# Bidirectional hybrid encoder layer: partial GLU groups, a third gate kept on chip, own rows projected by 256 columns, weights loaded piece by piece

### What does this kernel compute?

```python
h = rms_norm(h_stream, g_mix_pre[l])
proj = h @ w_in[l]                                     # (B, L, IN_COLS)
u_s, x_c, b_c, c_c, gl_s, gl_c = jnp.split(proj, splits, axis=-1)
# branch S: bidirectional S5 + GELU + GLU
y_s = s5_bidirectional(u_s, ...)                       # two scans along the sequence
y_s = jax.nn.gelu(y_s)
y_s = y_s * jax.nn.sigmoid(y_s @ w_glu[l] + b_glu[l])  # 1024 x 1024
y_s = y_s @ w_s_up[l]                                  # 1024 -> 2048
# branch C
v = centred_dwconv3(c_c * x_c, conv_w[l], conv_b[l])
y_c = (b_c * v) @ w_c_up[l]
merged = jax.nn.sigmoid(gl_s + gb_s) * y_s + jax.nn.sigmoid(gl_c + gb_c) * y_c
h_stream = h_stream + rms_norm(merged @ w_o[l], g_mix_post[l])
```

### What was edited?

- The GLU's matmul groups sum over eight blocks of features. Six of the sixteen groups are now issued with the first seven blocks ahead of the rest, each in a PSUM bank of its own, and the eighth block's matmul is added later. The other ten are issued whole.
- Gate 4 of branch S is computed in stage D and kept in SBUF, instead of in stage M. To make room the ring of y_c tiles shrinks from 7 to 5.
- Own rows 512 to 1023 are projected in two groups of 256 columns (after the sixth and the eighth of the tiles behind the first) instead of one of 512 columns.
- The GLU weights come in four pieces instead of two, each held back until a gate's store, and the pieces of the output weights are held back in another way. The first piece of the u weights waits for the fourth tile of x instead of the second.
- The store and load of the last scan block use other DMA queues, two more tiles share the first pair of normalised-row buffers, and the scheduler's model takes 0 instead of 0.08 us between dependent TensorE operations.

```diff
-HELD = (0, 2)
-LATE = (4, 6, 8, 10, 12, 14)
+HELD = (0, 2, 4)
+LATE = (6, 8, 10, 12, 14)
...
-                lat = 0.08 if self.ops[u].eng == e else 0.25
+                lat = 0.25 if self.ops[u].eng != e else 0.0 if e == "pe" else 0.08
...
-    slot_of = lambda i: i % 2 if i < 12 else (2, 3, 0, 1)[i % 4]
+    slot_of = lambda i: i % 2 if i < 14 else (0, 1, 2, 3)[i % 4]
...
-    def uproj(src, keys, blk, far):
+    def uproj(src, keys, j0, nj, far):
...
-            S.mms([(pb[:, 0:512], wus[:, m, k, :], src[:, k, :], k == 0, k == 15, 512) for k in range(16)],
+            w = 128 * nj
+            S.mms([(pb[:, 0:w], wus[:, m, k, :], src[:, k, :], k == 0, k == 15, w) for k in range(16)],
...
-        if i in (3, 8):
-            blk = 0 if i == 3 else 1
-            uproj(hT[:, :, 512 * blk:512 * blk + 512], [("hT", t, h) for t in range(4 * blk, 4 * blk + 4) for h in range(2)], blk, 0)
+        if i in (3, 6, 8):
+            j0, nj = {3: (0, 4), 6: (4, 2), 8: (6, 2)}[i]
+            uproj(hT[:, :, 128 * j0:128 * (j0 + nj)], [("hT", t, h) for t in range(j0, j0 + nj) for h in range(2)], j0, nj, 0)
...
-        S.dma("pool", flat(wus[:, m, :, :]), w_in[m], 1048576, "wus%d" % m, reads=[("xin1" if m == 0 else "xin3", 0)], writes=[("wus", m)])
+        S.dma("pool", flat(wus[:, m, :, :]), w_in[m], 1048576, "wus%d" % m, reads=[("xin3", 0)], writes=[("wus", m)])
...
-        S.dma("sp", g_d[b], flat(go[:]), 262144, gk, reads=[gk], writes=[("g_d", b)])
+        S.dma("act" if b == 7 else "sp", g_d[b], flat(go[:]), 262144, gk, reads=[gk], writes=[("g_d", b)])
...
-    for kq in range(2):
-        S.dma("pool", flat(wgl[:, 4 * kq:4 * kq + 4, :]), w_glu[:, 4096 * kq:4096 * kq + 4096], 2097152, "wgl%d" % kq, writes=[("wgl", kq)])
+    for kq in range(4):
+        S.dma("pool", flat(wgl[:, 2 * kq:2 * kq + 2, :]), w_glu[:, 2048 * kq:2048 * kq + 2048], 1048576, "wgl%d" % kq,
+              reads=[("gs_d", EARLY[kq + 1], 0)], writes=[("wgl", kq)])
...
-            S.dma("sp" if b < 7 or g8 % 2 else "act", gT[16 * g8:16 * g8 + 16, b, :, :], src, 32768, "gT%d" % b, reads=[("g_d", b)], writes=[("gT", b, g8)])
+            q = "sp" if b < 7 else ("sp", "act", "pool")[g8 % 3]
+            S.dma(q, gT[16 * g8:16 * g8 + 16, b, :, :], src, 32768, "gT%d%s" % (b, q), reads=[("g_d", b)], writes=[("gT", b, g8)])
...
+    def glu(m, blk, pb, pk, ks):
+        S.mms([(pb[:], wgl[:, k, 128 * m:128 * m + 128], gT2[:, k, 512 * blk:512 * blk + 512], k == 0, k == 7, 512) for k in ks],
+              WK + [("gT", k, g8) for k in ks for g8 in range(8)], [pk])
+
+    first = {}
+    for q, i in enumerate((4, 5, 6, 7, 0, 1)):
+        first[q] = (ps[i], ("ps", i))
+        glu(q // 2, q % 2, *first[q], range(7))
     for m in range(8):
         for blk in range(2):
-            pb, pk = bank("all")
-            S.mms([(pb[:], wgl[:, k, 128 * m:128 * m + 128], gT2[:, k, 512 * blk:512 * blk + 512], k == 0, k == 7, 512) for k in range(8)],
-                  [("wgl", 0), ("wgl", 1)] + GK, [pk])
+            if 2 * m + blk in first:
+                pb, pk = first[2 * m + blk]
+                glu(m, blk, pb, pk, (7,))
+            else:
+                pb, pk = bank("all")
+                glu(m, blk, pb, pk, range(8))
...
-            yi = (2 * m + blk) % 7
+            yi = (2 * m + blk) % 5
...
-            after = ([], [("g3", kq, 0)], [("mgd", 5 + kq, 0)], [("mgd", 10 + kq, 0)])[nb]
+            after = ([("gs_d", EARLY[5 + min(kq, 1)], 1)], [("g3", kq, 0)], [("mgd", 8 + kq, 0)], [("mgd", 12 + kq, 0)])[nb]
```

More of the change, by code:

```diff
@@ L413, in uproj @@
             pb, pk = bank("a")
-            S.mms([(pb[:, 0:512], wus[:, m, k, :], src[:, k, :], k == 0, k == 15, 512) for k in range(16)],
+            w = 128 * nj
+            S.mms([(pb[:, 0:w], wus[:, m, k, :], src[:, k, :], k == 0, k == 15, w) for k in range(16)],
                   [("wus", m)] + keys, [pk])
-            S.act(ubuf[:, m, 4 * blk:4 * blk + 4, off:off + 128], pb[:].rearrange("p (j n) -> p j n", j=4), AF.Copy, 512,
-                  [pk], [("ubuf", m, blk)])
-            if blk == 1:
+            S.act(ubuf[:, m, j0:j0 + nj, off:off + 128], pb[:, 0:w].rearrange("p (j n) -> p j n", j=nj), AF.Copy, w,
+                  [pk], [("ubuf", m, j0 // 2 + q) for q in range(nj // 2)])
+            if j0 + nj == 8:
                 uout(m, far)
     def uout(m, far):
-        S.dma("act", u_d[far, m], flat(ubuf[:, m, :, :]), 266240, "uo%d%d" % (far, m), reads=[("ubuf", m, 0), ("ubuf", m, 1), ("ubuf", m, 2)],
+        S.dma("act", u_d[far, m], flat(ubuf[:, m, :, :]), 266240, "uo%d%d" % (far, m), reads=[("ubuf", m, q) for q in range(5)],
               writes=[("u_d", m, far)])
@@ L427, in uedge_copy @@
         dst = mk(ubuf[:], [[1040, 8], [130, 8], [1, 2]], off=128 * far)
-        S.copy(dst, src, 128, ["uedge"], [("ubuf", m, 2) for m in range(8)])
+        S.copy(dst, src, 128, ["uedge"], [("ubuf", m, 4) for m in range(8)])
     def stage_a(i):
@@ L448, in stage_a @@
         if i in (12, 16):
-            uproj(hTf[:, :, :], [("hTf", t, h) for t in range(4) for h in range(2)], (i - 12) // 4, 1)
+            uproj(hTf[:, :, :], [("hTf", t, h) for t in range(4) for h in range(2)], i - 12, 4, 1)
     norm(0)
@@ L818, in _program @@
             S.dma("sp", gs_d[m][:, cs], kt[:], 262144, kk, reads=[kk], writes=[("gs_d", m, blk)], lag=2.0)
-    HOLD = [S.tile("hold%d" % i, [128, 512], F32, 65728 + 2048 * i) for i in range(4)]
+    HOLD = [S.tile("hold%d" % i, [128, 512], F32, 65728 + 2048 * i if i < 4 else 207040 + 2048 * (i - 4)) for i in range(6)]
     for h, m in enumerate(HELD):
@@ L837, in _program @@
             src = g_d[b].rearrange("(i c) (g n) -> g c i n", i=8, g=8)[g8]
-            S.dma("sp" if b < 7 or g8 % 2 else "act", gT[16 * g8:16 * g8 + 16, b, :, :], src, 32768, "gT%d" % b, reads=[("g_d", b)], writes=[("gT", b, g8)])
+            q = "sp" if b < 7 else ("sp", "act", "pool")[g8 % 3]
+            S.dma(q, gT[16 * g8:16 * g8 + 16, b, :, :], src, 32768, "gT%d%s" % (b, q), reads=[("g_d", b)], writes=[("gT", b, g8)])
     GK = [("gT", b, g8) for b in range(8) for g8 in range(8)]
     g3 = S.tile("g3", [128, 8, NTOK], BF16, 180416)
-    YR = [S.tile("yr%d" % i, [128, 512], F32, 196800 + 2048 * i) for i in range(7)]
+    YR = [S.tile("yr%d" % i, [128, 512], F32, 196800 + 2048 * i) for i in range(5)]
     WS = [S.tile("ws%d" % i, [128, 8, 128], BF16, 35904 + 2048 * i) for i in range(5)]
@@ L847, in _program @@
     gT2 = gT[:].rearrange("p b i n -> p b (i n)")
+    WK = [("wgl", kq) for kq in range(4)]
+    def glu(m, blk, pb, pk, ks):
[5 more added lines that the diff above has]
+        glu(q // 2, q % 2, *first[q], range(7))
     for m in range(8):
         for blk in range(2):
-            pb, pk = bank("all")
-            S.mms([(pb[:], wgl[:, k, 128 * m:128 * m + 128], gT2[:, k, 512 * blk:512 * blk + 512], k == 0, k == 7, 512) for k in range(8)],
-                  [("wgl", 0), ("wgl", 1)] + GK, [pk])
+            if 2 * m + blk in first:
[4 more added lines that the diff above has]
+                glu(m, blk, pb, pk, range(8))
             ti = (2 * m + blk) % 4
```

### What does the profiler show before the change?

One profiled execution on the slowest core, in us unless ns is written; L12 is line 12 of the kernel. 1 busy time (PEld: TensorE's weight loads), 2 busy tenths in 40 slices (PEclk: granted clock), 3 DMA queues, 4 the chain that ended last, 5 costly groups with the idle time before them and its releaser, 6 DMA issues.

```text
span 1867.5 us, 24863 instructions; the slowest of 8 cores (1852.5 to 1867.5 us)
## 1 busy us (share of the span) xinstructions
PE 1755.3 (94%) x9452; PEld 837.4 (45%) x9616; DVE 701.5 (38%) x820; ACT 491.9 (26%) x938; POOL 115.4 (6%) x222
## 2 busy tenths in 40 slices
PE   4799999999997959989999999999999999999997
PEld 2444555544443424434444444444444444444443
DVE  3674898978774724334531110111011100101024
ACT  4633756455645511013430000000000000101010
POOL 0000000000001001100000000000000000000000
PEclk9899999999998979999999999999999999999999
DMA  9662445456659767992554445554646431343446
GB/s 244 195 171 58 75 80 91 75 107 131 130 103 180 158 131 160 219 214 91 180 137 84 82 77 102 87 99 79 110 72 110 75 71 39 69 87 65 91 139 225
DMA packets 87445, 219.04 MB, mean 117 GB/s; under 512 B 34304, under 2 KB 34816, under 8 KB 80512
## 3 DMA queue, kind: packets, MB, share of 16 engines
q0 software_dynamic: 31392, 121.65, 38.8%
q1 hardware_dynamic: 52768, 90.88, 15.8%
q10 hardware_dynamic: 3168, 4.92, 0.7%
HBM read 303.32 MB, written 35.72 MB: 182 GB/s over the span
## 4 chain that ended last, share of the span: by engine, by line
PE 87%; DMA 5%; issue 2%; ACT 2%; DVE 2%; SPq 0%; ACTq 0%; DVEq 0%; POOLq 0%
PE ps L219 87%; DMA xin<-xseq 2%; DMA wr<-w_in 2%; DVE xs L244 1%; ACT xs L235 1%; PE ps L225 1%; DMA gT<-g_d 0%; DMA xr<-xseq 0%; DMA g_d<-go 0%; SPq L213 0%; ACT Xt L235 0%; ACTq L213 0%; DVE Pt L255 0%; DVE xg L244 0%; DVE os L244 0%
## 5 line engine op out<-in xcount | busy, mean ns | idle before, releaser
L219 PE MATMUL ps<-hN,wf 128*128 128x512 bf16 x2759 | 604.9, 379 | 3.0
L219 PEld LDWEIGHTS ps<-hN,wf 128*128 128x128 bf16 x2816 | 275.5, 98 | 331.8
L219 PE MATMUL ps<-hT,wr 128*128 128x512 bf16 (+1 forms) x1823 | 357.8, 351 | 19.2 <-DMA wr<-w_in 10.5
L219 PE MATMUL ps<-wfo,agr 128*128 128x512 bf16 x1380 | 302.6, 379 | 1.5
L241 DVE TENSOR_TENSOR agr<-ps,sgt 128x512 bf16<-128x512 f32 x88 | 60.9, 692 | 535.8 <-PE ps L219 535.8
L219 PEld LDWEIGHTS ps<-hT,wr 128*128 128x128 bf16 x1856 | 175.8, 97 | 184.0 <-issue 26.5
L219 PEld LDWEIGHTS ps<-wfo,agr 128*128 128x128 bf16 x1408 | 137.8, 98 | 166.1
L235 ACT ACTIVATE sgt<-ps 128x512 f32<-128x512 f32 x88 | 52.5, 597 | 535.1 <-PE ps L219 535.0
L219 PE MATMUL ps<-wo,mgd 128*128 128x512 bf16 x501 | 114.6, 389 | 6.2 <-DVE mgd L244 5.1
L241 DVE TENSOR_TENSOR facc<-ps,gp2a 128x512 f32<-128x512 f32 x24 | 16.6, 692 | 212.2 <-ACT sqj L235 151.4
L235 ACT ACTIVATE sqj<-ps 128x512 bf16<-128x512 f32 x32 | 19.1, 596 | 270.1 <-PE ps L219 268.4
(11 more groups left out here) (135 smaller groups left out, 1366.5 us busy)
## 6 DMA issues: line engine op xcount, KB each, us to landing
wf<-w_ffn_in POOLq DMA_DIRECT2D x88, 512.0 KB, 5.1
wr<-w_in POOLq DMA_DIRECT2D x50, 512.0 KB, 6.4
wfo<-w_ffn_out POOLq DMA_DIRECT2D x16, 1408.0 KB, 10.2
xin<-xseq SPq DMA_DIRECT2D x16, 1024.0 KB, 9.9
yc_d<-ys SPq DMA_DIRECT2D x32, 256.0 KB, 3.5
wo<-w_o POOLq DMA_DIRECT2D x16, 512.0 KB, 11.5
yr<-yc_d SPq DMA_DIRECT2D x32, 256.0 KB, 21.0
xr<-xseq SPq DMA_DIRECT2D x8, 1024.0 KB, 6.1
```

Source lines behind the costliest of these rows:

```text
L219: return lambda e: e.matmul(o, lhsT=l, rhs=r, start=st, stop=sp)
```

### How long did it take before?

| what | us |
|---|---|
| time, median of 3 runs | 1868.5 (1866.42 to 1872.94) |
| the profiled execution's own time | 1868.57 |
| span of its slowest core (core 6) | 1867.5 |
| spans of its eight cores | 1852.5 to 1867.5 |
| TensorE busy in that span | 1755.3 (94%) |
| VectorE busy | 701.5 (38%) |
| ScalarE busy | 491.9 (26%) |

### What happened to the run time?

Change in run time: -1.2%.

The changed kernel takes 1846.7 us (median of 4 runs, 1844.3 to 1848.3) against 1867.5 us for the kernel before on the same chip: 0.9882 of the time, 95% interval 0.9859 to 0.9904. On a second chip, where the kernel before takes 1875.0 us, it takes 0.9842 (0.9817 to 0.9868). The profiled execution took 1844.3 us.

What follows compares the result with a forecast made beforehand. TensorE was taken to set the time, its idle time being what could be won. The terms summed as 16 + 1 + 3 + 5 - 5 = 20 us less, giving 1848 us, between 1837 and 1861 us.

Steps and rivals of the forecast that it cites:

- 42 matmuls of partial GLU groups, 9.2 us, fill the wait for the last block: Between last scan block and GLU: six partial groups, 42 matmuls at 0.219 us, fill 9.2 us of TensorE's 20.6 us wait.
- Gate 4, 7.0 us, fills it too and leaves the merge stage: Same wait before the GLU: gate 4's 32 matmuls, 7.0 us, leave stage M; with the partial groups 16 us are filled.
- a way to a slower kernel: Stage M: weights and short y_c ring queue behind each other; hole kept plus 8 us of waits, 1877 us; slower, chance 0.04.
- The way of the last block through DRAM becomes 1 to 2 us shorter: Before the GLU: store of 5.8 us and loads of 9.2 us may shorten by 1 or 2 us, loads sharing three queues.
- No half clock behind the shorter wait, 3 us: At the GLU's start: first 22 matmuls took 7.83 us where 4.8 would do; the half clock should go, 3 us.
- 5 us from stage A: Stage A: half the second own projection fills 10.1 us idle before the seventh own tile; about 5 us reach the end.
- 5 us of costs: Whole kernel: 128 more, smaller matmuls, 1 or 2 us; later first weight piece, shorter y_c ring and shifted order, 3 us.

### Why was the prediction right, and where its terms were not?

Predicted were 1848 us (1837 to 1861); measured were 1846.7 us, 0.9882 of before. The main cause of the gain is that TensorE has work in its two largest holes, the wait of 20.6 us for the last scan block and the one of 10.1 us in stage A, and each change that fills one is worth the same. The partial GLU groups alone in the kernel before gave 0.9950, the new stage A alone 0.9948; taken out of the changed kernel, each costs about 0.6% (0.9903 and 0.9904 against 0.9842 on the same chip). The sum came out well by luck, because errors in its terms cancelled. By place: of the 25 us by which the output projection begins earlier (means of the cores), 7.4 us were won by stage D's first matmul, 9.8 us from there to the last scan block, 5.2 us from there to the up-projection and 2.9 us in the merge stage. The prediction had put all but 5 us of its gain behind the last scan block.

**42 matmuls of partial GLU groups, 9.2 us, fill the wait for the last block: right.** 9 us alone, 11 us in the changed kernel. The wait of 20.6 us became two of 5.1 us on the slowest core.

**Gate 4, 7.0 us, fills it too and leaves the merge stage: the first half right, the second failed.** With the gate put back into the merge stage the time was the same (0.9850 against 0.9842), and so was the start of the up-projection: its matmuls had gone into waits ahead of that. But the merge stage with 7 us more of matmuls was only 2 us longer. VectorE, which ends that stage, waited 51 us for the loads of y_c without the gate and 35 us with it, at a DMA share of 1.0. That share was 1.02 to 1.04 in the kernel before as well, between 720 and 800 us on every core, so it could be read ahead of the change. The prediction had seen that danger only as a way to a slower kernel, and did not take it off this term. That run also moved the partial groups ahead of the last scan block's matmuls, so it does not test the gate alone.

**The way of the last block through DRAM becomes 1 to 2 us shorter: failed.** From the last scan block's matmuls to the first GLU matmul that needs the eighth block it took 19.5 us before and 24.0 us after (means). The store was issued 1.1 us after the GELU was done, not at once, now that it stands in ScalarE's queue. The loads took 14.5 us from the first issue to the last landing instead of 11.0 us, 15.5 instead of 11.7 on the slowest cores; the 9.2 us of the prediction are those of the last load alone. They met five weight loads, issued between 657.0 and 660.0 us on the slowest core, instead of three, and between 658 and 672 us the DMA share was 0.93. GpSimd's own queue, in which two of the eight stand behind those weights, is the smaller part: they landed 1.0 us after the other six (mean). Where the order had let the weights land first, with gate 4 put back into the merge stage, the same eight loads took 4.0 us (mean, at most 4.7 us), at a DMA share of 0.32 on core 1. Over the cores of all kernels of this study their time goes with what other transfers, mostly these weights, moved beside them: 3.4 to 4.7 us with at most 0.1 MB, 5.2 to 6.9 us with 0.4 to 0.7 MB, 8.5 to 12.1 us with 1.1 to 1.4 MB, 12.2 to 16.7 us with 1.7 to 2.2 MB. That the weight loads slow them rests on this comparison; no run moved the weight loads alone.

**No half clock behind the shorter wait, 3 us: failed.** Waits of 5.1 us were enough. The 42 partial matmuls took 10.8 us where 9.2 would do, with a granted clock of 0.78 between 660 and 680 us, and after the second wait the clock fell again (86 matmuls in 20.86 us, where 18.8 would do). The two waits together cost 3.6 us at half clock, the one of before 3.0 us. Only where the groups came 0.7 us behind the work before them, in the kernel before with them alone, did they run at full clock, 9.22 us (41 of the 42 are recorded). The Trainium skill ("TensorE: Matmul & The Clock Gate", "Part 1: The HAM clock gate") gives the start-to-start time of matmuls of 512 columns as 426.7 ns at 1.2 GHz and 215.7 ns at 2.4 GHz. The trace agrees, with 0.43 us behind each wait and 0.22 us (10.74 us for 49) in dense stretches.

**5 us from stage A: right in kind, half the size.** Alone it gave 10 us. The groups of 256 columns took the idle 10.1 us down to 2.65 us, and the clock stayed up as well: over the first 140 us the mean granted clock rose from 0.949 to 0.995, and TensorE's busy time from 101 to 107 us (means of the cores). The prediction counted only the idle time. That the next waits behind, for normalisations, would swallow half of it did not come true. Nor did smaller matmuls cost anything.

**5 us of costs: not found where they were put.** The smaller matmuls cost nothing. What was lost is the loss told under gate 4, and counts once: the merge stage is 2.9 us shorter with 7.0 us less to do (means), and on the slowest core TensorE lost 10 us at its end instead of 5.1 us. What part the ring of y_c tiles has in it, 5 instead of 7, is not shown, as no run changed it alone. The four kernels with a ring of 7 waited 24 to 28 us for y_c (means), the one with a ring of 5 and as many gates in the merge stage 35 us, and their merge stages took 101.0 to 103.0 and 102.9 us.

**Not foreseen: the stretch from stage D's first matmul to the last scan block became 9.8 us shorter** (507.9 to 498.1 us, means) with 16 matmuls more in it, 3.5 us. TensorE's waits in it fell from 19.3 to 7.2 us, those for stage D's weights from 10.7 to 2.3 us. Three parts of the change share in this. With stage A alone put back into the changed kernel the stretch was 4 us longer and those waits 7.1 us. The other two were not settled by their times. Not holding the weight loads back brought those waits to 8.9 us but the time only from 0.9842 to 0.9862. The 0.08 us put back into the scheduler's model gave 0.9870 and the last scan block 7 us later. The held-back loads alone in the kernel before gained nothing, 0.9995: the last scan block came 6 us earlier, but its store then stood 6.7 us behind other issues of SyncE's queue and took 10.2 us to land (core 7). The Trainium skill ("DMA: Bandwidth & Descriptors", "Anatomy of one DMA — SWDGE (gpsimd) path") says that a DMA's semaphore wait is spent on the issuing sequencer, before dispatch. The trace of the changed kernel agrees: GpSimd's queue stood for 10.73 us until a gate's store had landed, and issued its weight load at 657.01 us. What held the other store was no such wait but issue time in the same queue: its data was ready at 661.3 us, and one issue followed the other until its own at 667.95 us.

**The parts are not independent.** With stage A as before, the changed kernel's seventh block was still being issued at 664.2 us (651.3 us in the changed kernel, same core), and its partial groups stood on all cores behind a single wait, for that block. They still ran for 7.1 us (mean) before the eighth block had landed, and from the last scan block to the up-projection this kernel took 45.2 us, as the changed kernel did. Its 12 us were lost ahead of the last scan block: stage D began 5.7 us later, and the stretch behind it was 4 us longer, with 7.1 us of waits for stage D's weights instead of 2.1 us. With the groups whole the last scan block came when it does in the changed kernel, and the 11 us were lost behind it, 56.2 us to the up-projection. So the two kernels lose about the same (0.9903 and 0.9904) in different places.

### What carries over to other kernels?

Matmuls that need only the early parts of a late operand are worth what they take, if the parts they need have really landed by then: look at the last load of the block before last, not at the last block alone. Look also at what else is in flight while the last block lands: with the weights of the next stage in flight the last block's loads took 14.5 us here, and 4.0 us where those weights had landed before. Work taken out of a stage is worth little where the DMA engines are full already, even if TensorE shows no wait; read the DMA share there and the waits of the engine that ends the stage. A part that speeds up a chain can gain nothing when the next link is issued in order on a busy queue, so follow the store and the load behind the last instruction that became faster.

### What did the runs show of the hardware?

- Waits of 5.1 us of TensorE were followed by matmuls at half clock, as the wait of 20.6 us was: 42 matmuls in 10.80 us against 9.2 us. After 0.7 us of waiting the same matmuls (41 recorded) took 9.22 us.
- Loads of 32 KB into 16 partitions, of which 56 stand between the scans and the GLU, are issued by SyncE one after another at about 0.55 us each (16 in 8.84 us, 16 in 9.50 us). Together they hold the queue for some 40 us (609.5 to 651.3 us on core 4 of the changed kernel). This, not the data, times the seventh block: it was in DRAM at 624.4 us, and its loads were issued from 646.3 us on.
- Eight such loads, issued over two or three queues, took 3.4 to 4.7 us until the last had landed with at most 0.1 MB of other transfers beside them, 8.5 to 12.1 us with 1.1 to 1.4 MB and 12.2 to 16.7 us with 1.7 to 2.2 MB. A store of 256 KB took 4.7 us in the kernel before and 10.7 us where three weight loads were issued just ahead of it (means).
- The same change measured 0.9882 on one chip and 0.9842 on another; the two intervals still touch (0.9859 to 0.9904, 0.9817 to 0.9868), so a difference between the chips is not shown.
